# Reordering VectorE and ScalarE work inside a gated-delta group

### What does this kernel compute?

```python
q = l2_norm(q) * HEAD_DIM ** -0.5; k = l2_norm(k)          # after silu(causal_dwconv(p_qkv, conv_w)), 4 taps
decay = exp(where(causal, gct[..., :, None] - gct[..., None, :], -inf))
lmat  = where(strict, einsum('bnihd,bnjhd->bnhij', kb, k) * decay, 0.0)
tinv  = unit_lower_inverse(lmat)
u, w  = tinv @ vb, tinv @ (kb * eg)
a_intra = einsum('bnihd,bnjhd->bnhij', q, k) * decay
def step(S, xs):
    v_new = u_n - w_n @ S
    o_n   = q_n @ S + a_n @ v_new
    S     = S * c_n + k_n.T @ v_new
o = rms_norm(o, norm_w) * silu(p_z)
```

### What does the change do?

The filler, the matmuls and the arithmetic are the same. What moves, for each delta group:

- VectorE: the product of the crossed blocks of `attn` goes from step 1 of the inverse to step 3, the crossed blocks of `pw` (with `attn_ready`) to step 4, and the two memsets of `attn` to the group's beginning.
- VectorE: the sum of tile (3, 0) leaves place 11 (ahead of `v_new`) and comes after `v_new` and the last tap of v.
- VectorE: taps 1 and 2 of v go ahead of `v_new`; tap 3 stays behind it.
- ScalarE: the first tap product of v (`begin(2)`) goes from behind the silu of q and k to ahead of place 12, and the silu of v goes behind the output's square and copy.

The sums and taps that move are those of the two full groups of each layer; the crossed blocks and memsets move in all three.

```diff
-SUMS_FULL = {1: (0, 0), 2: (0, 1), 5: (1, 0), 6: (1, 1), 8: (2, 0), 11: (3, 0), 15: (3, 1)}
+SUMS_FULL = {1: (0, 0), 2: (0, 1), 5: (1, 0), 6: (1, 1), 8: (2, 0), 15: (3, 1)}
...
@@ delta_act
             ins.then_inc(sem("u_copied"), 1)
+            begin(2)
             more(12)
             act.wait_ge(sem("state_done"), v)
             act.activation(state, ps[:, 3, 0:256], ACT.Copy).then_inc(sem("state_ready"), 1)
...
             ahead((0, 1))
-            begin(2)
             more(13)
-            ahead((2,))
             act.wait_ge(sem("o_done"), v)
             act.activation(e2, ps[:, 2, :], ACT.Square).then_inc(sem("o_squared"), 1)
             act.activation(o_m, ps[:, 2, :], ACT.Copy).then_inc(sem("o_copied"), 1)
+            ahead((2,))
             more(14, 15)
@@ delta_dve
             dve.tensor_copy(mats(gb), over(G)).then_inc(sem("g_spread"), 1)
+            for h in range(2):
+                dve.memset(halves(attn)[half_rows(1 - h), 2 * h:2 * h + 2, h, :], 0.0)
...
-                if k == 1:
+                if k == 3:
                     dve.wait_ge(sem("far_decayed"), v)
                     for h in range(2):
                         r, of = half_rows(h), slice(2 * h, 2 * h + 2)
                         dve.tensor_tensor(halves(attn)[r, of, 1 - h, :], far(ps[:, 7, :])[r, of, :], far(e2)[r, of, :],
                                           ALU.mult)
-                        dve.memset(halves(attn)[half_rows(1 - h), of, h, :], 0.0)
+                if k == 4:
                     for m in range(4):
                         r = half_rows(1 - m // 2)
                         ins = dve.scalar_tensor_tensor(far(pw)[r, m, :], far(e2)[r, m, :], vec[r, 10, m:m + 1],
...
             more(11)
+            if not last:
+                taps(2, (1, 2))
             dve.wait_ge(sem("u_copied"), v)
             dve.wait_ge(sem("ws_done"), v)
             dve.tensor_tensor(v_new.rearrange("p (h n) -> p h n", h=2), late(u_m),
...
             else:
-                taps(2)
+                taps(2, (3,))
+                sums(3, 0)
```

### What did one profiled run look like?

The page is one execution under the profiler, slowest core; times in us unless marked ns, Lnnn a source line. Parts: engine busy times, 40 slices in busy tenths (PEclk is TensorE's granted clock), DMA queues, the critical chain, the costliest instruction groups (busy, mean ns, idle before and its releaser), DMA issues.

```text
span 2266.7 us, 36915 instructions
## 1 busy us (share of the span) xinstructions
PE 2233.3 (99%) x13544; PEld 1907.1 (84%) x13544; DVE 1621.5 (72%) x2428; ACT 1109.8 (49%) x1570; POOL 39.7 (2%) x55
## 2 busy tenths in 40 slices
PE   9999999999999999999999999999999999999998
PEld 8887778888888888888888877788888888888887
DVE  6886775877877778545578877658777777774555
ACT  6565554644444444444465555555444444444444
POOL 0000010000000000000000000100000000000000
PEclk9999999999999999999999999999999999999999
DMA  8534446555555555555544433555555555555553
GB/s 253 172 124 129 131 140 214 161 192 190 191 190 187 185 185 204 188 200 203 193 149 149 149 112 112 166 187 186 185 186 190 192 191 191 191 211 186 185 195 139
DMA packets 295945, 401.31 MB, mean 177 GB/s; under 512 B 9384, under 2 KB 269634, under 8 KB 284098
## 3 DMA queue, kind: packets, MB, share of 16 engines
q1 hardware_dynamic: 295572, 400.22, 53.6%
q10 hardware_dynamic: 302, 0.13, 0.0%
HBM read 398.24 MB, written 2.10 MB: 177 GB/s over the span
## 4 chain that ended last, share of the span: by engine, by line
PE 87%; DVE 6%; ACT 2%; DVEq 2%; issue 1%; ACTq 0%; DMA 0%; POOL 0%; POOLq 0%
PE ps L1793 28%; PE ps L1799 14%; PE ps L1774 10%; PE ps L1776 10%; PE ps L1775 10%; PE ps L1833 8%; PE ps L1835 4%; DVE w_lo L1385 2%; DVEq L1585 1%; ACT w_hi L1153 1%; DVE scratch L554 0%; DVE h_both L1407 0%; DVE act_t L1655 0%; ACT scratch L422 0%; PE ps L880 0%
## 5 line engine op out<-in xcount | busy, mean ns | idle before, releaser
L1153 ACT ACTIVATE w_hi<-raw 128x1024 fp32r<-128x1024 f32 x740 | 781.1, 1061 | 957.7 <-PE ps L1799 522.3
L1385 DVE TENSOR_TENSOR w_lo<-raw,w_hi 128x1024 fp32r<-128x1024 f32 x744 | 899.1, 1228 | 441.6 <-ACT w_hi L1153 434.7
L1793 PE MATMUL ps<-h_both,w_hi 128*128 128x512 f32 x2816 | 885.0, 396 | 0.9 <-DVE h_both L1407 0.9
L1799 PEld LDWEIGHTS ps<-h_both,w_lo 128*128 128x128 f32 x2816 | 529.0, 188 | 125.1
L1799 PE MATMUL ps<-h_both,w_lo 128*128 128x256 f32 x2816 | 553.2, 278 | 0.0
L1793 PEld LDWEIGHTS ps<-h_both,w_hi 128*128 128x128 f32 x2816 | 428.6, 189 | 1.3 <-issue 1.3
L1833 PE MATMUL ps<-h_both,w_hi 128*128 128x512 f32 x1152 | 422.1, 407 | 0.0
L1774 PE MATMUL ps<-w_hi,h_both 128*128 128x512 f32 x960 | 376.3, 392 | 1.2 <-DVE w_lo L1385 0.6
L1776 PE MATMUL ps<-w_hi,h_both 128*128 128x512 f32 x960 | 373.7, 389 | 0.0
L1775 PE MATMUL ps<-w_lo,h_both 128*128 128x512 f32 x960 | 373.7, 389 | 0.0
L1835 PE MATMUL ps<-h_both,w_lo 128*128 128x256 f32 x1152 | 323.8, 281 | 0.0
(11 more groups left out here) (243 smaller groups left out, 1183.7 us busy)
## 6 DMA issues: line engine op xcount, KB each, us to landing
raw<-in_ffn_w_up SPq DMA_DIRECT2D x88, 2048.0 KB, 8.0
raw<-in_ffn_w_down SPq DMA_DIRECT2D x44, 2048.0 KB, 7.9
raw<-in_w_in SPq DMA_DIRECT2D x37, 2048.0 KB, 8.2
raw<-in_w_out SPq DMA_DIRECT2D x64, 512.0 KB, 6.2
x<-in_x SPq DMA_DIRECT2D x8, 256.0 KB, 6.1
raw<-in_w_in SPq DMA_DIRECT2D x4, 512.0 KB, 7.0
scratch<-in_norm_mix_post SPq DMA_DIRECT2D x2, 1024.0 KB, 9.4
scratch<-in_norm_ffn_post SPq DMA_DIRECT2D x2, 1024.0 KB, 9.9
```

The source lines that it names most:

```text
L1153: act.activation(weight_part(w_hi, q, s), raw_part(l, q, s), ACT.Copy).then_inc(hi_done, 1)
L1385: dve.tensor_tensor(weight_part(w_lo, q, s), raw_part(l, q, s), weight_part(w_hi, q, s).bitcast(F32), ALU.subtract).then_inc(lo_done, 1)
L1793: pe.matmul(ps[:, up_bank(q - P_UP, i), :], w_hi[:, own(q, s), c:c + P], h_both[:, k, :, :].rearrange("p a n -> p (a n)"), start=k == 0, s ...
L1799: return pe.matmul(ps[:, up_bank(q - P_UP, i), 0:T], w_lo[:, own(q, s), c:c + P], h_hi[:, k, :], start=False, stop=True, skip_group_check= ...
```

### What were the times without the change?

| | |
|---|---|
| time, median of 3 | 2268.49 us (2268.47 to 2269.84) |
| the profiled execution's own time | 2268.52 us |
| its span in the profile | 2266.7 us |
| TensorE matmul busy | 2233.3 us (99%) |
| VectorE busy | 1621.5 us (72%) |
| ScalarE busy | 1109.8 us (49%) |
| granted TensorE clock, mean | 0.997 |
| chain that ended last | TensorE 87%, VectorE 6%, ScalarE 2% |

### Faster or slower?

Faster: a run takes 1.1% less time than it did.

The kernel after takes 2243.2 us (median of 4 runs, 2242.79 to 2243.39) against 2268.48 us before (also of 4): ratio 0.9888, 95% interval 0.9871 to 0.9905, 25.3 us faster. The profiled execution took 2243.38 us, its span 2241.6 us (before 2266.7). The prediction was 2252 us with a range of 2247 to 2259, so the direction was right and the gain half as large again as forecast.

The account below looks back on a forecast made before the run. TensorE was taken to bound the kernel, so its waits count: v_new 10.1, inverse 4.4 and normed output 4.1 us make 18.6, less 1.9 lost in third groups, net 16.7 us: about 2252 us, range 2247 to 2259.

Parts of the forecast that it names:

- `v_new`: Four full groups: with the sum moved behind it, v_new no longer follows ScalarE's list, saving TensorE's wait of 10.1 us.
- The inverse's second step: Four full groups: without the crossed blocks, step 2 of the inverse comes about 2 us earlier, saving 4.4 us in all.
- The group's end: Four full groups: the reduce and o_ready move up, so TensorE's wait for the normed output goes, 4.1 us.
- The square's place: Group's end: the output's square no longer stands behind the silu of v, so reduce and o_ready come earlier, 4.1 us.
- The loss in the third group: Crossed blocks of pw, between the inverse's last step and u_and_w, lose at most 0.97 us in two groups, 1.9 us.

### Why was the prediction too small?

The main cause of the 25.3 us is that VectorE had been idle for 6.33 us of each full group, in front of a tile sum whose input ScalarE made late, with `v_new`, the three taps of v and the output's reduce (the first step of `o_ready`) queued behind it. The change moves the sum behind `v_new`, and two taps, with ScalarE's first product of v, into that idle time. So `v_new` is 4.56 us and the reduce 5.93 us earlier on the clock of the trace, and TensorE's waits for both are gone. The change without its move of the crossed blocks, which is a separate matter, made the kernel 21.1 us faster.

The forecast added up three of TensorE's listed waits, for `v_new`, for a step of the inverse and for `o_ready`, and took off a loss in the third group. The term that failed is the one for `o_ready`.

- **`v_new`, forecast 10.1 us: right.** TensorE's waits for it (2.54 us in each of four groups) went, and its progress gained 2.70 us in each, 10.8 us. The forecast said that `v_new` would no longer follow ScalarE's list; it still stands behind taps that need a product of ScalarE, but they wait only 0.21 us for it.
- **The inverse's second step, forecast 4.4 us for moving the crossed blocks: right.** It gained 1.18 us in each of four groups, 4.7 us. With the crossed blocks put back alone the kernel was 4.0 us slower.
- **The group's end, forecast 4.1 us: this term failed, in size and in mechanism.** It gave 11.0 us in four groups, from the last output product to the next group's start. The 4.1 us were TensorE's listed wait for `o_ready` alone. In the second full group TensorE also waited for the copy of the output (0.61 us). In the first full group of each layer it ran at half clock for some 3.4 us, which cost it 1.66 us and shortened its waits for the copy and for `o_ready` by nearly as much (2.90 us gained there in all, 2.63 us in the second group, without the slow clock). The group's end was set by VectorE and ScalarE, so the thing to count was how much earlier `o_ready` would come, not what was left of its delay in the listed wait.
- **The slow clock alone was not the missing 3.3 us.** With the wait for `v_new` filled by idle matmuls the half-speed stretch behind it went in the first full group, and the kernel did not get faster (2269.94 against 2268.29 us): the reduce stayed where it was, the wait for `o_ready` grew from 0.90 to 1.66 us, and one of 0.61 us for the copy came. A half-speed stretch that came elsewhere in that run cost 1.4 us, but the two runs with the highest mean granted clock (2268.09 and 2268.62 us) gained nothing either. By the Trainium skill (TensorE: Matmul & The Clock Gate, Terms) the penalty is about the throttled time x (1 - K/N), where K of N clock pulses are let through. For 3.4 us at half clock that makes an estimate of 1.7 us; the trace of the kernel before agrees for the stretch (1.66 us); the run with the wait filled does not for the program, where a later wait took the difference up. What such a stretch would cost in the finished change, where no wait follows, no run shows.
- **The square's place was the wrong reason.** The forecast put the group's end down to the output's square standing behind the silu of v. With that silu put back ahead of the square in the finished change the time stayed (2242.95 us). With the sum and the square moved but the taps left where they were, the kernel took 2257.45 us, and VectorE's reduce started without waiting for the square, right behind the taps and the sum. What gave the rest of the group's end back was to have the taps done before, with the product of ScalarE that they need. Moved alone in the kernel before, the square gave 4.4 us, since there it did stand behind the taps; that this is close to the forecast's 4.1 us is luck, because in the finished change its move gives nothing.
- **The terms don't add up part by part.** The sum moved alone took away all of TensorE's waiting for `v_new` (10.1 us listed, 10.8 us in effect), but made the kernel only 7.1 us faster: the waits at the group's end grew from 5.3 to 10.1 us. While another engine's chain sets the pace, a wait that is taken away comes back in part at the next place where TensorE needs that chain. The term for `v_new` counted in full only because the taps moved as well.
- **The loss in the third group, forecast 1.9 us at most: it was 0.8 us, and elsewhere.** TensorE waited there not for `attn_ready` but for a low weight part (0.57 us), which came late behind the crossed product of step 3, and 0.16 us for a result of ScalarE; the third group also shed a small wait that it had had before (0.29 us), so that 0.4 us were lost in each layer.

The timeline after shows the wait for the weight in the third group:

```profile
292.60 0.47 PE L1779 MATMUL ps<-w_hi,h_both 128*128 128x512 f32 x1 [0.57 <-DVE w_lo L1390]
```

Added up: 4.7 + 10.8 + 11.0 - 0.8 = 25.7 us of TensorE's progress in the six groups, with 25.1 us between the two spans. The forecast's 4.4 + 10.1 + 4.1 - 1.9 = 16.7 us is short by 9.0 us of that, 6.9 of them at the group's end.

That VectorE's reduce set the group's end in the kernel before is seen when both are counted from the group's own first matmul. Each row is a kernel against the one before, over its four full groups in the trace:

| what was moved | reduce earlier, us | group shorter, us |
|---|---|---|
| nothing; `v_new`'s wait filled with idle matmuls | -0.02 to 0.01 | 0.17 to 0.27; one 1.38 longer |
| the square alone | 1.39 to 1.44 | 1.13 to 1.63 |
| the sum alone | 2.14 to 2.29 | 2.14 to 2.47; one 0.89 |
| the sum and the square | 2.75 to 2.95 | 2.76 to 2.96; one 1.77 |
| the change without the crossed blocks | 5.48 to 5.52 | 5.14 to 5.56 |
| the whole change | 6.66 to 6.70 | 6.46 to 6.74 |

In each of the three groups named by themselves a half-speed stretch followed TensorE's last wait. In the last two rows TensorE no longer waits at the group's end, so there its own matmuls set the pace, and the reduce follows them.

The Trainium skill (PSUM — Partial Sum Buffer, Engine vs sequencer instructions) says that the queues of VectorE and ScalarE are strict FIFO. The traces agree: before, `v_new` came right behind the sum that had waited 6.33 us for ScalarE, though TensorE's product for it was there some 4 us earlier (`v_new` at 190.93, the product's matmuls from 186.06 to 186.67).

### What carries over to other kernels?

When an engine's list has a long idle stretch, ask what is queued behind it down to the end of the stage, not only which consumer waits next: all of it can move when the stall goes. Size such a term by how much earlier the last result of that list is made, from the timeline, up to the point where the consumer's own work sets the pace. The consumer's listed wait is only what is left of the delay: here 4.1 us were listed at the group's end, and 11.0 us came back. And when a single stall in a chain is taken away, look for the next one in the same list: moving the sum alone won 10.8 us at `v_new` and left 7.1 us in the end, and with the taps in the freed place and the square moved too it was 21.1 us.

### What did the runs show of the hardware that was not expected?

The granted clock fell to 0.50 (1.2 of 2.4 GHz) not while TensorE stood still, but some 1.5 us after it had resumed: idle from 188.96 to 191.49 us, clock 0.98 in 191 to 193, 0.50 in 193 to 196. The second full group had the same 2.54 us wait and no such stretch. With that wait filled to 0.53 us the stretch went, and in the second layer one came instead within 1 us of TensorE's resuming at a group's end, behind waits of 0.54 and 1.32 us. With the sum moved alone, where TensorE doesn't wait for `v_new`, one came at the end of the second full group of the first layer, behind waits of 1.09 and 1.33 us (0.50 from 263 to 266 us). What decides whether a wait is followed by such a stretch, these runs don't show. At half clock a pair of the filler's matmuls took 0.64 us instead of 0.35 us (starts of the pairs at 193.18 and 193.82, and at 200.15 and 200.50).

A wait also cost more than its listed idle time: 2.70 against 2.54 us at `v_new`, 1.18 against 1.11 us at the inverse, 0.84 against 0.61 us ahead of the turn of k and v. The profile counts the last matmul before a wait as busy to an end that is modelled, which may be part of the difference; no run separates it.
